# Sixteen dots at once at the start, the last additions of block 0 behind the output product, and gathers that need only row numbers

## What was changed

Before its index work VectorE makes 16 dots of block 0, not 8, so that each later stage deals with dots eight rows further on; the dots end with the `yb` products. The hooks are dealt out anew: two more before `heads(1)`, one more beside `select`, one fewer beside `heads(3)`, three inside the output product and four behind it, none in the query loop. The closing sums of block 0 move from behind the first dots of the later blocks to ahead of their first search. Two queries are made before the first scores; from then on query j + 1 stands behind the scores of j. The row numbers of a block-head are written before its gates, and GpSimd waits for them alone. For the last six units of the last block-head, weights and diagonals are made with the unit's own dots and not one unit later.

```diff
@@ -111,23 +111,21 @@
     def beside(place, what):
         BESIDE[place] = [("gate", gates_left.pop(0)) if c == "g" else ("quarter", quarters_left.pop(0)) for c in what]
 
-    beside("first", "qqqqggggqgqgg")
-    beside("second", "qgqgqgqgg")
+    beside("first", "qqqqggqgqgqgg")
+    beside("second", "gqgqgqgqggq")
     for b in (1, 2):
         for h in (1, 3, 5, 7):
             beside(("head", b, h), "q")
-    for n in range(4):
-        beside(("select", n), "gq")
-    for h in (1, 3, 5, 7):
+    for n, what in enumerate(("gq", "gq", "gq", "gqq")):
+        beside(("select", n), what)
+    for h in (2, 4, 6):
         beside(("head", 3, h), "q")
     for j in (3, 7):
         beside(("ya", j), "q")
     for j in (3, 7):
         beside(("yb", j), "q")
-    for n in range(4):
-        beside(("out", n), "q")
-    for j in range(5):
-        beside(("query", j), "q")
+    for n, what in enumerate(("q", "q", "q", "qqqq")):
+        beside(("out", n), what)
     assert not gates_left and not quarters_left
 
     def plan_turn(h):
@@ -212,11 +210,11 @@
         for h in range(2):
             plan(("h2T", b, h), "A")
     plan(("qry", 0), "A")
+    plan(("qry", 1), "A")
     for j in range(16):
-        if j + 1 < 16:
+        plan(("sc", j), "A")
+        if 0 < j < 15:
             plan(("qry", j + 1), "A")
-        plan(("sc", j), "A")
-        plan_beside(("query", j))
 
     FIRST_ROWS = []
     for q in range(QUARTERS0 + V_LAG):
@@ -226,6 +224,8 @@
             FIRST_ROWS += [("v", (q - V_LAG) // 4, 4 * ((q - V_LAG) % 4) + k) for k in range(4)]
 
     LAST = NG * PH
+    NUMBERS_AT = ROUTE_STEPS - 3
+    PROMPT = 6
     UNITS = [(head, (2 * p, 2 * p + 1)) for head in range(2, LAST) for p in range(PK // 2)]
     UNITS[-SINGLE // 2:] = [(LAST - 1, (k,)) for k in range(PK - SINGLE, PK)]
 
@@ -692,7 +692,7 @@
 
             def take_numbers(head):
                 now = idx_now[:, head % 2 * PK:(head % 2 + 1) * PK]
-                pool.wait_ge(route_step, (head + 1) * ROUTE_STEPS)
+                pool.wait_ge(route_step, head * ROUTE_STEPS + NUMBERS_AT)
                 pool.tensor_copy(now, ei[:, head * PK:(head + 1) * PK]).then_inc(idx_set, 1)
                 pool.wait_ge(idx_set, head + 1)
                 return now
@@ -1016,18 +1016,19 @@
                 take(("qry", j), qyT[:, j % 2, :], lambda ps: ps[:, 0:TG])
 
             take_q(0)
+            take_q(1)
             for j in range(16):
-                if j + 1 < 16:
-                    take_q(j + 1)
-                if j in (3, 5):
-                    gates_exp(PH + j // 2)
                 k = fills[("sc", j)]
                 act.wait_ge(filled, k + 1)
                 ps = quads(PS[:, k % BANKS, :])
                 nc.scalar.activation(XR[:, 0:2048].rearrange("p (j n) -> p j n", j=16)[:, j, :], ps[:, 0, :], ACT.Copy)
                 nc.scalar.activation(AI[:, 512:4608].rearrange("p (b j n) -> p b j n", b=2, j=16)[:, :, j, :],
                                      ps[:, 1:3, :], ACT.Copy).then_inc(act_read, 1)
-                beside(("query", j))
+                if 0 < j < 15:
+                    take_q(j + 1)
+                if j in (3, 5):
+                    gates_exp(PH + j // 2)
+
             def diagonal(head, k):
                 nc.scalar.activation(diag[:, k, :], ident[:, :], ACT.Copy,
                                      scale=aw[:, 2 * PK + k:2 * PK + k + 1]).then_inc(diag_ready, 1)
@@ -1054,11 +1055,12 @@
                 act.wait_ge(u_used, PK * head + ks[-1] + 1)
                 nc.scalar.activation(aw[:, PK + ks[0]:PK + ks[-1] + 1], aw[:, ks[0]:ks[-1] + 1], ACT.Gelu)\
                  .then_inc(gelu_ready, 1)
-                if n:
+                if 0 < n <= len(UNITS) - PROMPT:
                     diagonals(n - 1)
+                if n >= len(UNITS) - PROMPT:
+                    diagonals(n)
                 if ks[-1] == 11 and head + AHEAD < LAST:
                     gates_exp(head + PH + 1 + AHEAD)
-            diagonals(len(UNITS) - 1)
 
         @block.tensor
         def _(pe):
@@ -1362,17 +1364,17 @@
                 done(product(("qry", j), [(w[:, k, at:at + P], h2T[:, k, :]) for k in range(KD)], TG))
 
             query(0)
+            query(1)
             pe.wait_ge(sk_in, 16)
             for j in range(16):
-                if j + 1 < 16:
-                    query(j + 1)
                 fill_read(pe, ("qry", j))
                 ps = bank(("sc", j))
                 for b in range(NG):
                     last = nc.tensor.matmul(ps[:, b * P:(b + 1) * P], qyT[:, j % 2, b * P:(b + 1) * P], skT[:, j, :],
                                             start=True, stop=True)
                 done(last)
-                beside(("query", j))
+                if 0 < j < 15:
+                    query(j + 1)
 
             pe.wait_ge(act_read, read_by_then(len(reader) - 1, "A"))
             pe.wait_ge(dve_read, read_by_then(len(reader) - 1, "V"))
@@ -1785,7 +1787,7 @@
                 for part in range(7):
                     find0(head, part)
                 weigh0(head)
-            go_on(8)
+            go_on(16)
             for b in (1, 2):
                 for h in range(IH):
                     add_index(b, h)
@@ -1822,11 +1824,17 @@
                     else:
                         ins.then_inc(x_ready, 1)
                         dve.wait_ge(x_ready, b + 1)
-                    if row_now[0] < PK * PH:
-                        go_on(1)
-            weights0(PH - 1)
+                if n == 0:
+                    weights0(PH - 1)
             for b in LATER:
                 h2_block(b, x2[:, b - 1, :], h2[:, b - 1, :])
+            dve.wait_ge(v0_used, PK * PH)
+            for h in range(2):
+                cols = slice(512 * h, 512 * h + 512)
+                V.tensor_tensor(closing[:, cols], mods[:, 5, cols], sums[:, h, :], ALU.mult).then_inc(sums0_read, 1)
+                dve.wait_ge(sums0_read, h + 1)
+                V.tensor_tensor(x2_0[:, cols], x2_0[:, cols], closing[:, cols], ALU.add).then_inc(y0_ready, 1)
+            dve.wait_ge(y0_ready, 2)
 
             later = Scratch(T1, 1280, left=T2[:, 1536:1792])
             keys2 = v3(T1, 2, NKEYS, 1024)
@@ -1862,14 +1870,15 @@
                 if part == 3:
                     step_(V.tensor_scalar(s.part_u, s.pos, PK - 1, None, ALU.bitwise_and))
                     key_of(step_, s, 1)
+                    step_(V.scalar_tensor_tensor(out=ei[:, head * PK:(head + 1) * PK], in0=s.number[:, 0, :],
+                                                 scalar=float(NKEYS), in1=s.number[:, 1, :], op0=ALU.mult,
+                                                 op1=ALU.add))
+                    assert route_steps[0] == head * ROUTE_STEPS + NUMBERS_AT
                     dve.wait_ge(route_x, head + (PH + 1))
                     step_(V.tensor_reduce(st[:, 240:241], g_now[:, :], AX.X, ALU.add))
                     step_(V.reciprocal(st[:, 241:242], st[:, 240:241]))
                     step_(V.tensor_scalar(gates[:, head * PK:(head + 1) * PK], g_now[:, :], st[:, 241:242], None,
                                           ALU.mult))
-                    step_(V.scalar_tensor_tensor(out=ei[:, head * PK:(head + 1) * PK], in0=s.number[:, 0, :],
-                                                 scalar=float(NKEYS), in1=s.number[:, 1, :], op0=ALU.mult,
-                                                 op1=ALU.add))
 
             def route(head):
                 for part in range(4):
@@ -1889,16 +1898,6 @@
             for n in range(AHEAD):
                 fill_read(dve, ("sc", 2 * n + 1))
                 route(n)
-
-            def finish_first():
-                dve.wait_ge(v0_used, PK * PH)
-                for h in range(2):
-                    cols = slice(512 * h, 512 * h + 512)
-                    V.tensor_tensor(closing[:, cols], mods[:, 5, cols], sums[:, h, :], ALU.mult)\
-                     .then_inc(sums0_read, 1)
-                    dve.wait_ge(sums0_read, h + 1)
-                    V.tensor_tensor(x2_0[:, cols], x2_0[:, cols], closing[:, cols], ALU.add).then_inc(y0_ready, 1)
-                dve.wait_ge(y0_ready, 2)
 
             def finish(b):
 
@@ -1920,7 +1919,6 @@
                     dve.wait_ge(early_in[n % EARLY], 16 * (n // EARLY + 1))
                     dot(head, k, row(n % EARLY), products)
             fill_read(dve, ("sc", 15))
-            finish_first()
             for head in range(2):
                 weights(head, head, range(PK))
                 route(head + AHEAD)
@@ -1930,13 +1928,14 @@
                     m = (head - 2) * PK + k
                     dve.wait_ge(pair_in[m % PAIRS], 16 * (m // PAIRS + 1))
                     dot(head, k, pair(m)[:, 0:D])
-                if n:
+                if 0 < n <= len(UNITS) - PROMPT:
                     weights(2 + n - 1, *UNITS[n - 1])
+                if n >= len(UNITS) - PROMPT:
+                    weights(2 + n, head, ks)
```

(1 more changed line is left out.)

## The computation

```python
def peer_ffn(h, wq, subkeys, u, vtab):
    qry = (hf @ wq).reshape(T, PEER_HEADS, 2, PEER_DKEY // 2)
    sc = jnp.einsum('thpd,hpnd->thpn', qry, subkeys).astype(jnp.float32)
    s1, i1 = lax.top_k(sc[:, :, 0], PEER_TOPK)
    s2, i2 = lax.top_k(sc[:, :, 1], PEER_TOPK)
    cand = (s1[..., :, None] + s2[..., None, :]).reshape(T, PEER_HEADS, PEER_TOPK * PEER_TOPK)
    cidx = (i1[..., :, None] * PEER_NKEYS + i2[..., None, :]).reshape(T, PEER_HEADS, PEER_TOPK * PEER_TOPK)
    top_s, pos = lax.top_k(cand, PEER_TOPK)
    eidx = jnp.take_along_axis(cidx, pos, axis=-1)
    gates = jax.nn.softmax(top_s, axis=-1).astype(h.dtype)
    ...
        a = jax.nn.gelu(jnp.einsum('td,thkd->thk', xb, u[eb]), approximate=False)
        return jnp.einsum('thk,thkd->td', gb * a, vtab[eb])
```

## Baseline

| | before |
|---|---|
| time, median of 3 | 1883.09 us (1882.41 to 1889.58) |
| profiled execution: its time, its span | 1885.19 us, 1883.5 us |
| TensorE matmul busy | 1529.9 us (81%) |
| VectorE, ScalarE, GpSimd busy | 1258.9, 422.2, 779.2 us |
| one dot of block 0 (line 1725) | 1224 ns |
| moved by DMA | 637.18 MB, mean 338 GB/s |
| DMA rate, 1000 to 1050 us and 1050 to 1800 us | 421 and 419 GB/s |
| DMA rate, 825 to 850, 850 to 875, 875 to 900 us | 148, 190, 317 GB/s |

### One profiled run, no edit

How to read it: one execution, slowest core, us unless ns; L and a number is a source line. 1 busy time by engine, 2 the same in 40 slices (tenths; PEclk the granted TensorE clock), 3 DMA queues, 4 the chain that set the end, 5 groups by cost and what they waited for, 6 DMA issues and landing times.

```text
span 1883.5 us, 15346 instructions
## 1 busy us (share of the span) xinstructions
PE 1529.9 (81%) x4780; PEld 744.5 (40%) x4780; DVE 1258.9 (67%) x3089; ACT 422.2 (22%) x1044; POOL 779.2 (41%) x721
## 2 busy tenths in 40 slices
PE   5999889897768579999999777777777677777777
PEld 2544654753334235665643332232233223323232
DVE  5456322569867966636757777777777777777754
ACT  2105422112122023021232222222222222222211
POOL 1000000343667747634765444444444454444441
PEclk8999989898868779989999999999999999999999
DMA  9852224686888959966999999999999999999995
GB/s 356 301 183 89 90 112 181 247 323 209 322 326 309 404 212 381 412 265 240 400 383 422 422 421 421 422 421 422 420 422 422 421 421 418 406 423 401 422 417 243
DMA packets 121907, 637.18 MB, mean 338 GB/s; under 512 B 15457, under 2 KB 15585, under 8 KB 72161
## 3 DMA queue, kind: packets, MB, share of 16 engines
q0 software_dynamic: 96768, 536.91, 71.0%
q1 hardware_dynamic: 25058, 99.29, 13.8%
HBM read 634.06 MB, written 2.10 MB: 338 GB/s over the span
## 4 chain that ended last, share of the span: by engine, by line
PE 40%; DMA 35%; DVE 17%; issue 3%; POOL 2%; ACT 2%; SPq 1%; DVEq 0%; ACTq 0%; POOLq 0%
PE PS L1079 20%; DMA WR<-in_peer_uv,idx_now 17%; PE PS L1384 12%; DMA MODS<-in_peer_uv,idx_now 9%; DMA FQ<-in_peer_uv,idx_now 4%; DVE WR L1725 3%; DVE WR L1880 2%; PE PS L1349 2%; DMA WR<-in_peer_u,AI 2%; PE PS L1213 2%; DVE VG L1641 1%; DVE selw L1640 1%; PE PS L1085 1%; DMA WR<-in_w_packed 1%; POOL WR L679 1%
## 5 line engine op out<-in xcount | busy, mean ns | idle before, releaser
L1384 PE MATMUL PS<-WR,SM 128*128 128x512 f32 x1056 | 499.6, 622 | 141.0 <-ACT SM L1032 140.9
L1880 DVE CUSTOM_DVE_ANT_0 WR<-WR,HT 128x1024 f32<-128x1024 f32 x264 | 320.6, 1225 | 151.3 <-DMA WR<-in_peer_uv,idx_now 139.3
L701 POOL DMA_INDIRECT WR<-in_peer_uv,idx_now x232 | 269.0, 1160 | 311.3 <-PE PS L1384 295.1
L1384 PEld LDWEIGHTS PS<-WR,SM 128*128 128x128 f32 x1056 | 200.4, 197 | 438.0 <-issue 221.0
L664 POOL DMA_INDIRECT WR<-in_peer_u,AI x119 | 133.6, 1122 | 234.4 <-DVE onorm L1691 118.8
L1055 ACT ACTIVATE aw<-aw 128x2 f32<-128x2 f32 x177 | 36.0, 203 | 689.4 <-DVE aw L1880 689.4
L1079 PE MATMUL PS<-HT,WR 128*128 128x384 f32 (+1 forms) x464 | 175.9, 540 | 3.9 <-DVE SM L1581 3.7
L1725 DVE CUSTOM_DVE_ANT_0 WR<-WR,MODS 128x1024 f32<-128x1024 f32 x119 | 145.0, 1224 | 39.1 <-DMA WR<-in_peer_u,AI 36.3
L679 POOL DMA_INDIRECT WR<-in_peer_v,idx_now x118 | 129.7, 1099 | 86.5 <-PE PS L1213 33.8
L1384 PE MATMUL PS<-FQ,SM 128*128 128x512 f32 x240 | 111.7, 609 | 27.3 <-ACT SM L1032 27.3
L1032 ACT ACTIVATE SM<-ident,aw 128x128 f32<-128x128 f32 x384 | 130.0, 386 | 16.6 <-PE PS L1384 12.1
(11 more groups left out here) (323 smaller groups left out, 2067.3 us busy)
## 6 DMA issues: line engine op xcount, KB each, us to landing
WR<-in_w_packed SPq DMA_DIRECT2D x31, 1024.0 KB, 7.9
WR<-in_w_in SPq DMA_DIRECT2D x4, 4096.0 KB, 13.6
XR<-in_w_ada SPq DMA_DIRECT2D x16, 1024.0 KB, 5.2
WR<-in_w_ada SPq DMA_DIRECT2D x4, 2048.0 KB, 13.3
WR<-in_w_out SPq DMA_DIRECT2D x1, 4096.0 KB, 13.6
WR<-in_peer_uv,idx_now POOLq DMA_INDIRECT x232, 18.3
WR<-in_w_in SPq DMA_DIRECT2D x1, 3072.0 KB, 12.3
FQ<-in_w_packed SPq DMA_DIRECT2D x3, 1024.0 KB, 7.1
```

What stands on the lines that cost most here:

```text
L701: pool.indirect_dma_start(at, None, table[0], bass.IndirectOffsetOnAxis(ap=index, axis=0)).then_inc(arrived, 16)
L1384: last = nc.tensor.matmul(sums_of(head // PH)[:, h, :], diag[:, k, :], v[:, 512 * h:512 * h + 512], start=head % PH == 0 and k == 0, stop= ...
L1880: V.tensor_tensor_reduce(u, u, h2[:, head // PH, :], 1.0, 0.0, ALU.mult, ALU.add, products[:, k:k + 1]).then_inc(u_used, 1)
```

## Forecast, written ahead of the run

VectorE was taken to set most of the pace to about 700 us, TensorE to 940, DMA engines after 1007. Terms summed to about -3.4 us, a smoother ring gave -2: 1878 us, range 1867 to 1889.

## Timing with the edit

Change in run time: +0.72%.

The changed kernel took 1895.68 us (median of 5, 1893.64 to 1902.29), the kernel before 1883.44 us beside it (median of 5, 1882.41 to 1889.58): a ratio of 1.0072, 95% interval 1.0048 to 1.0097. It is 12 us slower. The profiled execution had a span of 1893.4 us (1883.5 before).

What follows compares the result with a forecast made beforehand.

Steps and rivals of the forecast that it cites:

- the front: Selections: second eight dots cost nothing inside 15.64 us of VectorE's waiting; moved half search up to 5 us, counted +2.
- the query order: Query loop: each score product follows its query, so TensorE waits about 0.55 us for ScalarE's copy, fourteen times: +7.7 us.
- the late rows: Selections and heads: rows arriving late, named only with the added search in the slower case, +12 us together.
- the ring of rows: Gathered rows and their slots: runs smoother with dots ahead, -2 us.
- a way to the other side: Added search and late rows hold both selections and heads, +12 us, ending at 1893 us; slower given 0.12.
- Output product and gap: Output product -1.85 and perhaps 1 us less waiting; last rows land about 10 us into the gap, delaying transposes, +6.
- The output stage's own gain: Inside the output product: one quarter fewer on TensorE, -1.85 us, and perhaps 1 us less waiting; -2.85 in the sum.
- Queries: Query loop on TensorE: five quarters leave, -10 us; waits for ScalarE's copy, +7.7 us.
- The clock: First two queries, 13.47 us at a lowered clock: a busier gap may return half the loss to 10.7, -1.3 us.
- Closing sums and tail: Closing sums leave the path but Gelu stands there, -1.2 us; TensorE one row behind after the last dots, -3.7.
- Earlier row numbers: Row numbers 0.8 us earlier change nothing where DMA is full.
- The end moves with the first addition: After 1007 us DMA engines limit at 421 GB/s; the end moves only with TensorE's first row addition (943.69) and the tail.

Runs made afterwards that it cites:

- three edits: Changed kernel with first addition ahead of second block's index scores, old query-loop order, three quarters behind output product: 1870.99 us (0.9937); again 1868.32 us (0.9910).

## Looking back

### Why the prediction was wrong

The main cause, and the step on which the prediction failed, is the front. The change puts VectorE eight dots further on, but leaves the first addition of block 0's `v` rows behind the second block's index scores on TensorE. So from its second dot in the second selection on VectorE needs rows that find no free slot before that addition: GpSimd stood for 19.43 us, VectorE waited 12.9 us (0.4 before), and the second selection ended 16.1 us late. With that one addition moved ahead of the index scores and all else as changed, the kernel took 1884.12 us, 11.9 us less by the ratios, which is about the whole of the measured loss. It isn't the only loss: the new order of the query loop costs as much, and with the old order alone put back the kernel took 1881.24 us, 13.7 us less. Either loss alone is made up for by the change's gains, both together are not; the prediction had priced the query order at 7.7 us and the late rows at nothing. With both put back the kernel took 1873.06 us, 0.55% under the kernel before.

**The front: missed.** The prediction said that the second eight dots fall into 15.64 us of waiting and cost nothing there, that half a head's search moved into the selections costs up to 5 us there and 2 us in the end, and that the ring of rows (the 13 slots that gathers fill and dots and additions free) runs 2 us smoother. The first held: the index scores began 1.35 us earlier than before. The second was nearly so: the first selection took 5.0 us longer, and 2.5 us were left at the end of the second with the one addition moved. The third is the step that failed: -2 us was forecast, without a row to show it, and VectorE's waits for rows in the second selection grew by 12.5 us, of which the time lost 11.9. It took the ring as a matter of pace and didn't ask which addition frees the slots of the first rows that the next selection needs. The order of gathers answers that: six quarters of `u` alone, then `u` and `v` in turn, in 13 slots. Counted from 0, the rows for dots 32 to 35 go into one slot of a `u` row and three slots of the first `v` quarter: the row of dot 32 was asked for at 438.11 and its dot didn't wait, that of dot 33 was asked for at 458.47 and its dot waited 6.54 us. Before, the second selection began with dot 24, and the addition had the time of eight dots and a search; now it begins with dot 32, and there is none.

The prediction did name a way to the other side, in which the added search and late rows hold both selections and the heads, for +12 us and an end at 1893, and gave a slower kernel a chance of 0.12. Added to its 1878 that makes 1890, and not 1893. Late rows did hold the second selection, by 12.5 us; the first selection had no wait for rows, and the search took the smaller part. The heads were not held by rows: from the second selection's end to 700 us VectorE waited 5.4 us for them, and 19.3 us in the kernel before. So the smoother ring was there, but behind the loss. VectorE's waits for TensorE's products grew from 7.1 to 14.5 us in the same stretch, and the third selection still ended 14.4 us late. The prediction named late rows without the slots and without the addition that frees them, so their price was not worked out.

**Output product and gap: right in mechanism, a little small.** The prediction gave +6 us for the last three rows, asked for when the first of the four quarters behind the output product is added and landing about 10 us into the gap. They were issued at 829.57 to 832.34 and the wait for them ended at 839.45, 12 us behind the last output product; the term measured +7.1 us. In kernels that had the one addition moved and the old order of queries, three quarters behind the product and not four made the time fall by 4.7 us by the medians, 6.6 us by the ratios. The output stage's own gain (-2.85 forecast) can't be told from the front's delay, which shrank from 14.4 to 7.9 us between the third selection and the end of that stage.

**Queries: mis-sized.** Forecast were -10 for the five quarters, +7.7 for TensorE's waits for the copy, and -1.3 for the clock. Measured were -11.1 (10.1 for the additions and 0.2 for each of the five queries beside them, 5.36 for 5.16), +12.7 (14 times 6.74 less 5.83), and -2.9. The wait alone was nearly the forecast one, 0.62 us each and not 0.55 (0.50 for the copy, the rest hand-overs), 8.7 us in all. What was left out is that scores behind a wait take 0.94 us and not 0.67, 0.27 more, fourteen times 3.8; the last 0.3 us are queries of 5.18 and not 5.16 us. The stage gave 1.4 us where 3.6 were forecast.

The Trainium skill, "TensorE: Matmul & The Clock Gate", section "Step-by-step: what each phase is for", says that weights of a next tile are loaded while the running matmul is still at work. The trace agrees: in the kernel before, the weight loads of the scores began at 890.84, while the query ahead of them ran until 891.33, and six instructions of scores took 0.67 us. In the changed kernel the weights are what ScalarE had just copied; the loads began at 864.66, together with the scores, and these took 0.94 us. That the late load is the whole of the 0.27 us is likely, but no run isolates it.

**The clock: small term, right sign, twice the size.** The prediction gave -1.3 us for a higher clock in the first two queries. They took 13.47 us in the kernel before, where the granted clock was 0.67 of full speed in the 12 us ahead of them (between its two levels of 1.2 and 2.4 GHz, behind TensorE's wait for VectorE), and 10.59 us in the changed kernel, where it was 0.87 in the 27 us ahead. TensorE was busy for 7.46 of those 12 us and for 19.34 of those 27, so the gap was busier, as was said, though by little. Half of this was given back later: the first stretch of additions for the later blocks took 65.11 us, not 63.62, with a clock of 0.86 from 950 to 975 us (0.93 from 938 to 963 us before).

**Closing sums and tail: right.** From the last scores to the first addition were 4.1 us before and 3.0 us after, close to the forecast -1.2: the closing sums of block 0 are gone from there, and Gelu with its table load of 1.28 us stands there now. In the tail the time from the last dot to the sums fell from 6.6 to 3.5 us, -3.1 where -3.7 was forecast. Earlier row numbers moved nothing that can be seen, as forecast: the last dot is 13.0 us late and the first addition was 12.5 us late, with the DMA engines full in between.

**The end moves with the first addition: right.** The prediction held that from 1007 us on the DMA engines set the pace and that the end follows the moment at which TensorE begins to add. That moment was 956.2, 941.4, 943.1 and 933.3 us in the profiled executions of the changed kernel, with the one addition moved, with the old query order, and with three edits; their spans were 1893.4, 1878.7, 1878.1 and 1867.9 us, 935 to 937 us later each time (934 to 937 over all seven profiled executions with the change, 940 in the kernel before, whose tail is 3.1 us longer). In the long stage, 1050 to 1800 us, the changed kernel moved 420 GB/s and the kernel before 419. The Trainium skill, "DMA: Bandwidth & Descriptors", section "Where 436 GB/s comes from", puts the ceiling of the sixteen engines' ports at 435 GB/s, and gives 425 GB/s as measured for a large transfer; the trace agrees with a stage that is close to that limit. The same section has about 358 GB/s bind where the transfer is from HBM; the 420 GB/s measured here decide.

### What to carry to other kernels

When work is pulled ahead in a ring of buffers, take the first items that the next stage needs, find out whose release frees their slots, and where that release stands in the program of the engine that makes it. Free time on the engine that is pulled ahead says nothing of that. An engine that hands a result to another and takes it back in its very next step pays the hand-over in every round of the loop; one more item between hides it. And several losses of the size of the gains can lie one behind another on one path. Put them back one at a time and then together, since each alone may bring the time back to where it was and look like the whole cause.

### What was not expected of the hardware

Executions of one program differ in how late the middle part ends. The kernel with three quarters behind the output product, and not four, runs the same program as the changed one up to there, yet its second selection ended at 517.8 (516.8 in the changed kernel) and its third at 687.4 (678.9). The four profiled executions that had the one addition moved, all alike up to there, ended their third selection between 667.2 and 675.3. The granted clock was lower in the stretches between, 0.71 against 0.76 from 517 to 600 us and 0.71 against 0.82 from 640 to 680 us. Which came first, the longer waits or the lower clock, isn't shown. So it is the times of several executions, and not one trace, that size each edit here.
